# Hybrid decoder layer on eight cores: the prefix state computed one 128-token tile at a time, with tokens on partitions

### What does this kernel compute?

```python
h = rmsnorm(x, norm_w)                       # x: 2048 features
a_u, a_v, a_g, b_q, b_k, b_v, b_r, b_g, x_q, x_g = jnp.split(h @ w_in, split_points(), axis=-1)
a_o = spatial_gating(a_u, rmsnorm(a_v, a_vnorm_w), a_ws, a_bs)
log_a = jax.nn.log_sigmoid(b_r @ b_wa + b_ba) / 16        # b_r: rank 16; 384 key columns
# gla, per head, over the tokens in order:
#   S_t = diag(exp(log_a_t)) S_(t-1) + k_t^T v_t ;   o_t = q_t S_t
o_b, s_new = gla(b_q, b_k, b_v, log_a, s0)
o_x = memory_attention(x_q, mk, mv)          # 256 memory tokens
branches = concatenate([a_o * silu(a_g), rmsnorm(o_b, b_onorm_w) * silu(b_g), o_x * silu(x_g)])
y = rmsnorm(x + branches @ w_out, final_norm_w)
```

### Which lines change?

The prefix is worked in eight tiles of 128 tokens, from the last to the first. Tokens are on partitions in the keys and in the gates. The scan is replaced by f32 matmuls of TensorE: `maskU`, a strict triangle, sums the log gates of the later tokens of a tile, and `ones_f` adds `acc`, in which GpSimd has summed all tiles that were worked before. The product of keys and decay is then `kob_p` itself, so `kout_p`, its transposes and their copies are gone. The key weights lie in one slab (`W[0]`) and are issued ahead of GpSimd's other work, in four loads, instead of after the fourth row tile has landed. Main blocks 0 and 1 get their gates during M; the last three main tiles, the gates of block 2 and the exponentials of the keys are placed between the main keys. Row buffers and the areas of memory are laid out anew. Of a replaced order of work, only the new lines are shown here.

```diff
-PB = [(0, 512), (512, 256), (768, 256)]
-PRE_ROWS = (4, 5, 6, 7, 2, 3, 0, 1)
-
-KP_GROUPS = [((0, 1), (2,)), ((0, 1, 2),), ((0, 1, 2),)]
+PRE_ROWS = (7, 6, 5, 4, 3, 2, 1, 0)
...
+            def rank(act_T, t0, n, what):
+
+                br = gate_bank(("r",) + what)
                 for k in range(16):
                     j = 32 * (k % 4)
-                    ins = pe.matmul(P[br][j:j + 32, 0:n], lhsT=rw[:, k, :], rhs=(preT if g == "p" else hT)[:, k, t0:t0 + n], start=(k < 4), stop=(k >= 12))
...
+            def pre_rank(i):
+                pe.wait_ge(S["hT"], at("hT", i, 1))
+                rank(preT, i * 128, 128, ("p", i))
+
+            def pre_z(i):
+                pe.wait_ge(S["rT"], at("rT", "p", i))
+                take_at(3, ("z", "p", i, 0))
+                pe.matmul(P[3][:, 0:384], lhsT=rT[:, i * 128:(i + 1) * 128], rhs=bwa[:], start=True, stop=True).then_inc(S["z_mm"], up("z_mm", "p", i, 0))
+                held[3] = ("sp", "p", i, 0)
+
+            def pre_keys(i):
+                bk = take(("k", "p", i))
+                tok(bk, preT, i * 128, W[0], 0, 384, "k_mm", "p", i)
+                held[bk] = ("kob_p", i)
+
+            def pre_sums(i):
+                take_at(0, ("B", i))
+                if i:
+                    pe.wait_ge(S["acc"], at("acc", i - 1))
+                    pe.matmul(P[0][:, 0:384], lhsT=ones_f[:], rhs=acc[(i - 1) % 2][:], start=True, stop=False)
+                pe.wait_ge(S["sp"], at("sp", "p", i, 0))
+                pe.matmul(P[0][:, 0:384], lhsT=maskU[:], rhs=gtl[i % 2][:], start=(i == 0), stop=True).then_inc(S["u_mm"], up("u_mm", i))
+                held[0] = ("ex_p", i)
...
+            banks(1, 2)
+            gate_ring["banks"] = [4, 5]
+            warm(12)
+            rows_tr(0)
+            warm(12)
+            pe.wait_ge(S["w_r"], at("w_r"))
+            pre_rank(0)
+            warm(4)
+            pe.wait_ge(S["bwa"], at("bwa"))
+            pre_z(0)
+            rows_tr(1)
+            pe.wait_ge(S["wk"], last("wk"))
+            pe.wait_ge(S["cst"], at("cst", "maskU"))
+            for i in range(8):
+                if i:
+                    rows_tr(i + 1)
+                    pre_z(i)
+                pre_keys(i)
+                if i < 7:
+                    pre_rank(i + 1)
+                pre_sums(i)
+
+            rows_tr(9)
+            pe.wait_ge(S["kob_p"], at("kob_p", 6))
+            banks(1, 2, 0)
             gate_ring["banks"] = [3, 4, 5]
+            for k in range(2):
+                m_part(k, 0, 7)
+            m_part(2, 0, 7)
+            pe.wait_ge(S["kob_p"], at("kob_p", 7))
             for k in range(3):
+                m_part(k, 7, 8)
+            rows_tr(10)
             for k in range(3, 16):
                 m_part(k, 0, 8)
+                if k == 4:
+                    decay(0)
+                if k == 5:
+                    rows_tr(11)
+                if k == 7:
+                    z(0)
+                    rows_tr(12)
                 if k == 9:
+                    rows_tr(13)
+                if k == 12:
+                    decay(1)
                 if k == 14:
+                    z(1)
+
+            keys(0, 0)
+            rows_tr(14)
+            keys(0, 1)
+            keys(0, 2)
+            rows_tr(15)
+            keys(1, 0)
+            rows_tr(16)
+            keys(1, 1)
+            keys(1, 2)
+            decay(2)
+            keys(2, 0)
+            z(2)
+            keys(2, 1)
+            keys(2, 2)
             banks(0, 1, 2, 3, 4, 5)
+            gate_ring["banks"] = []
...
+            def prefix_decay(i):
+                act.wait_ge(S["u_mm"], at("u_mm", i))
+                if i >= 2:
+                    act.wait_ge(S["kob_p"], at("kob_p", i - 2))
+                act.activation(out=ex_p[i % 2][:], in_=P[0][:, 0:384], func=AF.Exp, scale=1.0 / 16).then_inc(S["ex_p"], up("ex_p", i))
...
+            for i in range(8):
+                r_copy("p", i)
+                if i:
+                    prefix_decay(i - 1)
+                gate_magnitude("p", i, 0)
+                gate_log("p", i, 0)
+                if i == 0:
+                    square(2)
+                if i == 1:
+                    square(3)
+                if i >= 1:
+                    square(i + 3)
+            prefix_decay(7)
...
+            def prefix_rows(i):
+                dve.wait_ge(S["k_mm"], at("k_mm", "p", i))
+                dve.wait_ge(S["ex_p"], at("ex_p", i))
+                dve.tensor_tensor(out=kob_p[:, i, :], in0=P[bank_of["k", "p", i]][:, 0:384], in1=ex_p[i % 2][:],
+                                  op=ALU.mult).then_inc(S["kob_p"], up("kob_p", i))
...
+            features(0)
+            for i in range(8):
+                if i:
+                    prefix_rows(i - 1)
+                features(i + 1)
+                log_gate("p", i, 0)
             features(9)
+            prefix_rows(7)
...
+            for j in range(4):
+                pool.dma_start(out=W[0][:, 4 * j:4 * j + 4, :], in_=dr["w_k"][j]).then_inc(S["wk"], up("wk", j, by=16))
...
+            def later_sums(i):
+
+                pool.wait_ge(S["sp"], at("sp", "p", i, 0))
+                if i:
+                    pool.wait_ge(S["acc"], at("acc", i - 1))
+                    if i >= 2:
+                        pool.wait_ge(S["u_mm"], at("u_mm", i - 1))
+                    pool.tensor_tensor(out=acc[i % 2][:], in0=acc[(i - 1) % 2][:], in1=gtl[i % 2][:], op=ALU.add).then_inc(S["acc"], up("acc", i))
+                else:
+                    pool.tensor_copy(out=acc[0][:], in_=gtl[0][:]).then_inc(S["acc"], up("acc", 0))
+
+            for i in range(3):
                 rows(i)
+            for i in range(7):
+                later_sums(i)
+                rows(i + 3)
+            for i in range(10, 15):
...
+            chunk_decay(0)
+            chunk_decay(1)
+            for name in ("q", "v0", "v1"):
+                load(name)
+            rows(15)
+            rows(16)
+            for j in range(2, 9):
+                chunk_decay(j)
```

More of the change, by code:

```diff
@@ L173, in program @@
         W = [sb(f"W{i}", [128, 16, 384], BF16) for i in range(4)]
-        area(W0)
-        wk = [sb(f"wk{c}", [128, 16, 128], BF16) for c in range(3)]
-        area(W0 + 4 * 12288)
         K0 = place["at"]
@@ L181, in program @@
         preT = sb("preT", [128, 16, 1024], BF16)
-        ex_p = [sb(f"ex_p{i}", [128, 512], F32) for i in range(2)] + ex_p
+        ex_p = [sb(f"ex_p{i}", [128, 384], F32) for i in range(2)]
+        maskU = sb("maskU", [128, 128], F32)
+        ones_f = sb("ones_f", [128, 128], F32)
+        assert place["at"] <= W0
+        area(BR0 + 32768)
+        ws_f = sb("ws_f", [128, 4, 128], F32)
+        wss_f = sb("wss_f", [128, 4, 128], F32)
         area(BR0)
@@ L186, in program @@
         area(BR0 + 12288)
-        xsb = [sb(f"xsb{i}", [128, D], BF16) for i in range(3, 6)]
-        assert place["at"] <= BR0 + 2048 * 12 + 12288
+        xsb_late = [sb(f"xsb{i}", [128, D], BF16) for i in range(3, 6)]
+        xf2 = sb("xf2", [128, D], F32)
+        assert place["at"] <= BR0 + 32768
         area(W0 + 12288)
         x_tok = sb("x_tok", [128, 8, D], BF16)
-        ws_f = sb("ws_f", [128, 4, 128], F32)
-        wss_f = sb("wss_f", [128, 4, 128], F32)
+        xsb2 = sb("xsb2", [128, D], BF16)
+        assert place["at"] <= K0
+        G0 = K0 + 45568
         area(K0)
-        xf = [sb(f"xf{i}", [128, D], F32) for i in range(3)] + xf_pre
-        xsb_late = xsb
-        xsb = [sb(f"xsb{i}", [128, D], BF16) for i in range(2)]
-        rT = sb("rT", [128, NT], F32)
[L201 to L207, removed]
+        kob_p = sb("kob_p", [128, 8, 384], BF16)
+        xsb0 = sb("xsb0", [128, D], BF16)
+        acc = [sb(f"acc{i}", [128, 384], F32) for i in range(2)]
+        assert place["at"] <= K0 + 13824
+        area(K0 + 13824)
+        xf = [sb(f"xf{i}", [128, D], F32) for i in range(2)] + [xf2] + xf_pre
+        xsb = [xsb0, sb("xsb1", [128, D], BF16), xsb2] + xsb_late
+        rT = sb("rT", [128, NT], F32)
+        gte = [sb(f"gte{i}", [128, 384], F32) for i in range(2)]
+        gtl = [sb(f"gtl{i}", [128, 384], F32) for i in range(2)]
+        assert place["at"] <= G0
         area(G0)
@@ L301, in main_blocks @@
             return [(c, b) for b in range(3) for c in range(3)]
-        def xbuf(i):
-            return i if i < 7 else (i - 7) % 3
+        gate_list = [("p", i, 0) for i in range(8)] + [("m", b, c) for b in range(3) for c in range(3)]
         def tile_of(n):
@@ L394, in z, with decay @@
-            def z(g, b):
-                t0, n = (PB if g == "p" else TB)[b]
-                pe.wait_ge(S["rT"], at("rT", g, b))
+                    ins = pe.matmul(P[br][j:j + 32, 0:n], lhsT=rw[:, k, :], rhs=act_T[:, k, t0:t0 + n], start=(k < 4), stop=(k >= 12))
+                ins.then_inc(S["r_mm"], up("r_mm", *what))
+                held[br] = ("rT",) + what
+            def decay(b):
```

(197 more changed lines are left out.)

178 lines of the change are left out of this document (37 added, 141 removed).

### What did one profiled run look like?

How to read it: one execution, slowest core, us unless ns; L and a number is a source line. 1 busy time by engine, 2 the same in 40 slices (tenths; PEclk the granted TensorE clock), 3 DMA queues, 4 the chain that set the end, 5 groups by cost and what they waited for, 6 DMA issues and landing times.

```text
span 690.7 us, 12984 instructions; the slowest of 8 cores (678.8 to 690.7 us)
## 1 busy us (share of the span) xinstructions
PE 640.5 (93%) x4821; PEld 379.2 (55%) x4821; DVE 274.7 (40%) x510; ACT 219.6 (32%) x477; POOL 176.5 (26%) x261
## 2 busy tenths in 40 slices
PE   4788798999999999999899898999999999999995
PEld 2345655566666568555456565666655544444442
DVE  0466668744100202433134534246325563343334
ACT  3456566532114112211125434353412211111122
POOL 4634245430002223221044434162321100000001
PEclk8998889999999999999999999999999999999998
DMA  8993340599800898999955499399999423354333
GB/s 201 314 240 124 122 152 33 68 183 176 153 4 0 138 158 124 208 195 218 193 114 107 84 142 157 75 129 141 185 221 177 80 85 121 134 201 153 122 123 121
DMA packets 62093, 98.04 MB, mean 142 GB/s; under 512 B 2640, under 2 KB 47440, under 8 KB 57296
## 3 DMA queue, kind: packets, MB, share of 16 engines
q0 software_dynamic: 48528, 44.17, 46.0%
q1 hardware_dynamic: 13504, 53.04, 22.7%
HBM read 125.49 MB, written 15.89 MB: 205 GB/s over the span
## 4 chain that ended last, share of the span: by engine, by line
PE 74%; DMA 9%; ACT 4%; issue 4%; DVE 4%; POOL 3%; SPq 1%; DVEq 0%; ACTq 0%; POOLq 0%
PE P L343 31%; PE P L780 18%; PE P L349 15%; DMA ss<-S0f 4%; DMA S0f<-s 3%; DMA xf<-xpre 2%; PE P L478 2%; PE T L367 1%; PE P L399 1%; POOL x_tok L1450 1%; ACT xsb L808 1%; POOL xsb L1450 1%; PE P L763 1%; PE P L526 1%; DVE preT L1088 1%
## 5 line engine op out<-in xcount | busy, mean ns | idle before, releaser
L343 PE MATMUL P<-hT,W 128*128 128x384 bf16 x1392 | 238.1, 328 | 4.2 <-ACT branchT L871 3.9
L343 PEld LDWEIGHTS P<-hT,W 128*128 128x128 bf16 x1392 | 133.8, 98 | 93.2 <-issue 11.0
L780 PE MATMUL P<-wo,branchT 128*128 128x512 bf16 x576 | 124.7, 379 | 0.0
L349 PE MATMUL P<-W,hT 128*128 128x384 bf16 x576 | 95.2, 326 | 0.0
L780 PEld LDWEIGHTS P<-wo,branchT 128*128 128x128 bf16 x576 | 56.2, 98 | 67.7
L349 PEld LDWEIGHTS P<-W,hT 128*128 128x128 bf16 x576 | 55.7, 98 | 37.1 <-issue 0.2
L871 ACT ACTIVATE branchT<-P 128x384 bf16<-128x384 f32 x48 | 23.4, 490 | 103.4 <-PE P L343 97.5
L1397 DVE TENSOR_TENSOR ysl<-P,xres 128x512 f32<-128x512 f32 x36 | 24.9, 692 | 74.7 <-PE P L780 74.3
L1065 ACT ACTIVATE xres<-ysl 128x2048 f32<-128x2048 f32 x8 | 15.3, 1910 | 94.9 <-DVE ysl L1397 94.9
L1434 POOL DMA_DIRECT2D W<-w_in x14 | 16.5, 1182 | 64.5 <-PE P L343 51.5
L1439 POOL TENSOR_SCALAR nms<-nss 128x1 f32<-128x1 f32 x19 | 4.5, 238 | 102.5 <-ACT mxsb L808 43.7
(11 more groups left out here) (192 smaller groups left out, 802.3 us busy)
## 6 DMA issues: line engine op xcount, KB each, us to landing
W<-w_in POOLq DMA_DIRECT2D x13, 1536.0 KB, 21.6
xf<-xpre SPq DMA_DIRECT2D x8, 1024.0 KB, 19.1
xf<-xp SPq DMA_DIRECT2D x8, 1024.0 KB, 5.3
wo<-w_out POOLq DMA_DIRECT2D x4, 2048.0 KB, 43.7
xres<-xp SPq DMA_DIRECT2D x8, 1024.0 KB, 4.8
yp<-ysl SPq DMA_DIRECT2D x8, 1024.0 KB, 4.0
S0f<-s SPq DMA_DIRECT2D x16, 288.0 KB, 9.0
ss<-S0f SPq DMA_DIRECT2D x16, 288.0 KB, 8.4
```

The lines of the kernel that those rows point to most:

```text
L343: ins = pe.matmul(P[b][0:m, 0:n], lhsT=w[:, k, c0:c0 + m], rhs=act_T[:, k, t0:t0 + n], start=(k == 0), stop=(k == 15))
L349: ins = pe.matmul(P[b][:, 0:n], lhsT=act_T[:, k, t0:t0 + 128], rhs=w[:, k, c0:c0 + n], start=(k == 0), stop=(k == 15))
L780: ins = pe.matmul(P[b][:, 0:512], lhsT=branchT[:, k, t * 128:(t + 1) * 128], rhs=wo[q][:, k, :], start=(k == 0), stop=(k == 15))
```

### How fast was the old version?

| | |
|---|---|
| median of 3 runs | 688.3 us (685.3 to 689.6) |
| profiled execution, span of the slowest core | 690.7 us |
| PE busy | 640.5 us (93%) |
| DVE, ACT, POOL busy | 274.7, 219.6, 176.5 us |
| chain that ended last | PE 74%, DMA 9%, ACT 4%, issue 4% |
| granted TensorE clock, all cores | 0.976 to 0.983 |
| PE busy at 0 to 50 us | 44.2 us, a part of it warm-up matmuls that compute nothing |

### What happened to the run time?

Run time went up by 1.2%.

The changed kernel takes 697.6 us (696.7 to 699.1, 4 runs) against 688.6 us (685.3 to 689.6, 4 runs), a ratio of 1.0125 with a 95% interval of 1.0094 to 1.0157. It is slower, by 1.3%. In a second comparison, on another chip, the ratio was 1.0168 (1.0111 to 1.0225).

A forecast was written before the change was run, and what follows sets the result against it. Front bound by small stages with waits, its new loop by TensorE: 104.9 less 5 and 2.2, plus 10.7 and 2, gives 110.4 us; with 6 us waits from 30 us, queries start at 146.4 instead of 151.6, giving 683 us (674 to 692).

The forecast's parts named there:

- What bounds the front: Up to the queries: a chain of small stages, some 15 us waits and about 5 us lower clock; gains reach the end.
- The baseline: Start of the queries: 151.6 us before the change, against 146.4 us forecast, a gain of 5 us.
- The sum of the new front: Up to the queries: 110.4 us of PE work, 6 us of waits, from 30 us on; queries start at 146.4 us.
- 5 us off: Front's TensorE work: 5 us subtracted from 104.9 us for the clock, granted at 0.93 before.
- ranks: Front's TensorE work: ranks of 128 columns instead of 256 and 512 add about 2 us by estimate.
- The sums: Prefix loop: 15 added f32 products of 128x384, at 0.71 us each, add 10.7 us on TensorE.
- The loop: Prefix tiles: bound by TensorE, 6.3 us of PE per tile against under 5 us on DVE, ACT and POOL.
- The start at 30 us: Prefix loop: start set by loads; key weights read as much as three tiles and share the first rows' line.
- one lump of 6 us: Front up to the queries: 6 us of waits left, added to 110.4 us of PE work.
- The way to the other side: Front: weights land at 36 us, eight chains wait 1 us each; queries near 158 us, kernel 695 us; slower over 1%: 0.11.
- first half: Prefix start: key weights land only at 36 us because eight row tiles share the line.
- The short waits: Prefix loop: eight short chains of product, exponentials and sum each leave 1 us of wait.

The follow-up runs named there:

- all six variants: Changed kernel with bf16 sums (694.5 us), tiles after key weights (695.0), both (691.1), last block in M (700.0), that with bf16 sums (696.6); kernel before, key weights first (700.4).

### Why was the prediction wrong?

The prediction said 683 us, a gain of 5 us; the kernel went from 688.6 to 697.6 us.

**The main cause.** The prefix got more work for TensorE on a path where TensorE had become the limit, and its start waits for loads that share one line. The 15 f32 products that replace the scan are 12.9 us of busy TensorE time on core 0, 11.1 us on the chain (one product of 0.84 us, six turns of 0.84 + 0.65 us, and a last one of 0.65 + 0.65 us), while the transposes that went away were 1.8 to 2.2 us. The key weights, issued early, landed only at 32.2 us in the profiled run, as they shared the line with the row tiles, and TensorE stood still for 13.4 us. So the prefix keys started 6.7 us earlier than before, but from there to the first product of M it took 53.4 us instead of 41.2.

Each cost was lowered by itself. With the operands of the sums in bf16 instead of f32, M started 4.7 us earlier. In two kernels that were compared on one chip, both with the last main block prepared during M, the bf16 sums gave 4.7 us by the median core (that is, the median of the eight cores' spans, as a difference to the kernel before). With row tiles 2 to 9 issued behind the key weights, M started 3.0 us earlier and the median core gained 3.2 us, again on one chip. With both edits, M started 8.0 us earlier (78.2 us instead of 86.2, and 80.3 before the change), and the ratio to the kernel before fell to 1.0020 (0.9985 to 1.0055), from 1.0125 and 1.0168 in the two comparisons of the changed kernel. A part of that fall comes from the kernel before, which was slower in that comparison (689.8 us, against 688.6 and 686.4); the kernel itself went from 697.5 to 691.1 us. The two costs explain the later start of M (5.9 us by the medians); a further 4.8 us were lost between M and the prefix state, on waits between the main keys, which is taken up below.

**What bounds the front: half right.** The prediction said that the front is a chain of small stages with waits in it, and that what is won or lost there reaches the end. It does: over the second comparison of the changed kernel and all six variants, the first product of the prefix state started 4.6 to 12.8 us later than before the change, and the median core was 4.3 to 14.4 us slower, in nearly the same order. But it took waits in one place for time that a new order would free. On core 0, without warm-up, TensorE worked for 126.8 us up to the state product before (143.2 less 16.4) and for 139.2 us after (147.2 less 8.0). That is 12.4 us more (1.5 us of it are the queries at a lower clock, 24.96 us at 0.94 instead of 23.44 us at 1.00), and all that was not such work shrank by just 1.5 us (41.6 to 40.1). The difference is the 10.9 us by which the state product of core 0 started later (168.4 to 179.3).

**The baseline: the step that failed first.** The prediction set its new start of the queries, 146.4 us, against 151.6 us before the change. That is core 2, the slowest in the profile, and its front was the latest of all eight. The state product started at 174.9 us there, at a median of 168.6 us over the cores. With the 23.4 us of queries taken off, the median core had its queries at 145.2 us, 6.4 us earlier than the number that the forecast was set against. On that base its own sum was no gain at all, but 1 us of loss. (The table before gives TensorE 44.2 us of busy time in the first 50 us; the trace has 33.8 us on core 2 and 33.4 to 35.4 us over the cores.)

**The sum of the new front: the work right in total, waits and start too small.** Predicted were 110.4 us of TensorE work, 6 us of waits and a start at 30 us. Core 0 measured 111.3 us busy from the first prefix keys to the queries (50.7 + 30.4 + 30.2), 10.6 us of waits and a start at 32.45 us. So the errors were 0.9, 4.6 and 2.5 us, and the queries started at 154.3 us instead of 146.4. That the work fits is in part luck. The prediction took 5 us off because the clock would no longer be lowered; but the granted clock was 0.92 over the 50.7 us of the loop and 0.96 over the 30.2 us of the main keys, by estimate 5.3 us lost, about as much as before (0.93 over 81.5 us, 5.7 us). This was offset in part by 2.5 us of warm-up products that lay in its window of before and have no counterpart in the new stretch, and by ranks that cost 1.1 us more (3.3 instead of 2.2 us) and not 2.

- The sums were priced at 10.7 us and took 11.1 us on the chain. This term was right. By the Trainium skill (FP8 and Floating Point Precision, TensorE Precision Notes), a true f32 product makes 4 passes through the array; the trace agrees: 0.65 us for an f32 product of 128x384 behind another one, and 2.60 us for 16 such products in bf16, 0.163 us each.
- The loop was said to be bound by TensorE at 6.3 us a turn; from the fourth turn it took 6.02 us without a gap. That was right, and it is why the added products could not hide.
- The start at 30 us was argued from the key weights reading as much as three row tiles. They landed at 32.2 us. The Trainium skill (DMA: Bandwidth & Descriptors, Queues, rings and completion order) says that a DMA engine takes turns between the queues that have work; the trace agrees, as loads that were issued together landed in turn: on core 0 the four loads of the key weights, issued from GpSimd at 2.4 to 4.0 us, landed at 15.8, 21.5, 27.0 and 32.2 us, and the three row tiles issued from SyncE at 2.9 to 3.9 us at 20.8, 26.8 and 31.8 us.
- The price of an idle start was left out. TensorE's granted clock was 0.54 from 20 to 30 us and 0.60 from 30 to 40 us, near the lower level of 1.2 GHz, after the engine had done nothing since 19 us. The first 16 products took 5.28 us, not 2.60. The same price was paid behind the waits between the main keys: the queries took 23.5 us on all eight cores before, and 24.8 to 26.4 us on four of eight in the changed kernel (two of eight in its second profile).
- A wait of 2.7 us for a tile in the third turn was not foreseen. ScalarE squares tile 3 only behind the rank and the gates of tile 1, and found the tile there: its square, at 42.3 us, waited for no load.
- Of the waits, 5.6 us stood between the main keys (1.9 and 0.5 us for transposed tiles, 2.8 us for the decayed keys that hold the bank, 0.4 us for a cast). The prediction had one lump of 6 us for all stages. Putting the last main block back into M did not win them: that kernel took 700.0 us.

**The way to the other side** was given as weights at 36 us and 1 us of wait in each of the eight turns, with queries near 158 us and 695 us for the kernel. Only its first half came, and smaller: the weights were late, at 32.2 us. The short waits did not come, as the loop ran without a gap from the fourth turn. Its 158 us is also not the sum of its terms (36 + 110.4 + 8 is 154.4 us, or 160.4 us with the 6 us of other waits). That its time is near the measured one is luck: it was set against the same late baseline.

**What stays open.** With both edits (sums in bf16, tiles behind the weights) M starts 2.1 us earlier than before the change, and yet the median core is still 4.3 us behind. The loss lies between the first product of M and that of the prefix state. Taken core by core, this stretch is 88.3 us before, 93.1 us after and 93.4 us with both edits (medians). TensorE's busy time in it is nearly the same, 84.7, 85.1 and 85.0 us; its idle time is 3.7, 8.0 and 8.5 us, and some 6 us of the latter two stand between the main keys, where the kernel before has none. By the traces, then, the rest is these waits. Which change would remove them was not found: the one run that tried another place for the last block made them no smaller (8.8 us) and the kernel slower.

### What carries over to other kernels?

Price new work for an engine by whether that engine is the limit in the new order, not in the old one: a scan on VectorE that hides costs less than a product on TensorE that cannot. A load that is issued early does not land early when others are in flight with it; two needs of one line are to be summed, and when one of them is put first, the wait is to be looked for at the other. A milestone is to be read as a median over the cores on both sides, since the slowest core of one profile may be the slowest just because its start was late.

### What did the runs show that was not expected?

- The order of the loads alone, in the kernel before, moved the time by 14.5 us of 686 (ratio 1.0219), though the bytes are the same. The median core lost 10.7 us, and the slowest core more than that: the first prefix keys started between 46.0 and 52.2 us, depending on the core, instead of between 37.5 and 41.4.
- Two edits that moved the start of M by 4.7 and 3.0 us, each too small for the interval of its own ratio to show, moved it by 8.0 us together, and the ratio fell to 1.0020.
- Waits of TensorE cost twice: where 6 us of them stand between the main keys, the queries behind them, with unchanged work, took up to 26.4 us on some cores instead of 23.5 us. In every kernel whose main keys run in one piece they took 23.5 us on all eight cores.
